# Latent attention scores as split fp32r products, with a stacked rotary part and a new step order

## The diff under test

The queries and keys of a pair are rounded to fp32r by ScalarE (`high_`), VectorE subtracts to get the rest (`low_`), and a score is three fp32r products for the 128 plain dimensions. The rotary part has 64 dimensions: for head `x` its rounded query lies on partitions `64x` to `64x+63` of `b_qp` and its rest on the other 64, and the rotary key, which lies twice on the 128 partitions, is split once; so the rotary part is two products over 128 partitions, with the key's rounded part and with its rest. The normed values are written over `b_ri` first. The steps' order is changed on all three engines, the 128-wide turned weights get a place of their own in the bank (`2 * P` on), the two reciprocals of a block are one instruction, and the outputs are copied out of `obank` by ScalarE and no longer by VectorE.

```diff
@@ TensorE
                         if k == 0:
-                            pe.wait_ge(q.b_normed, 5 * s)
-                            pe.wait_ge(q.b_rope, s)
-                        wait(pe, q.b_biased, 8 * (s - 1) + 2 * k)
-                        qb = slice(i * P, (i + 1) * P)
+                            pe.wait_ge(q.qk_split, B_QK + 6 * s)
+                        qb, keys = slice(i * P, (i + 1) * P), slice(0, LEN[i])
+                        (q_hi, q_lo), (k_hi, k_lo) = b_q[1 - par], b_k
                         for x in range(2):
-                            pe.matmul(scores[:, x, 0:LEN[i]], b_qn[:, 1 - par, x, qb], b_kn[:, 1 - par, x, 0:LEN[i]],
-                                      start=True, stop=False)
-                        for x in range(2):
-                            rows = slice(64 * x, 64 * x + 64)
-                            pe.matmul(scores[:, x, 0:LEN[i]], b_qp[rows, 1 - par, qb], b_kp[rows, 0:LEN[i]],
-                                      start=False, stop=True).then_inc(q.b_scored, 1)
+                            wait(pe, q.b_biased, 8 * (s - 1) + 2 * k - 1 + x)
+                            to = scores[:, x, keys]
+                            pe.matmul(to, q_hi[:, x, qb], k_hi[:, x, keys], start=True, stop=False)
+                            pe.matmul(to, q_hi[:, x, qb], k_lo[:, x, keys], start=False, stop=False)
+                            pe.matmul(to, q_lo[:, x, qb], k_hi[:, x, keys], start=False, stop=False)
+                            pe.matmul(to, b_qp[:, x, qb], b_kp_hi[:, keys], start=False, stop=False)
+                            pe.matmul(to, b_qp[:, x, qb], b_kp_lo[:, keys], start=False, stop=True).then_inc(q.b_scored, 1)
...
                             pe.wait_ge(q.b_weights, n + 1)
-                            wait(pe, q.b_tcopied, n - 1)
-                            turn_weights(b_sc[:, x, i, :], i, turn[:, x, :]).then_inc(q.b_turned, 1)
+                            if k < 3:
+                                wait(pe, q.b_tcopied, n - 1)
+                            to = turn[:, x, 2 * P:] if k == 3 else turn[:, x, :]
+                            turn_weights(b_sc[:, x, i, :], i, to).then_inc(q.b_turned, 1)
...
                 if s == 1:
-                    rotated_(0); sums(4, 0)
-                lin_(1); turn_(2, s - 2, late); score(0); lin_(2); lin_(3); sums(0)
-                turn_(3, s - 2, late); score(1); lin_(4); sums(1); product(0); score(2); sums(2); lin_(5)
-                product(1); turn_(0); sums(3); lin_(6); score(3); rotated_(); sums(4); turn_(1)
+                    rotated_(0); sums(4, 0); lin_(1); lin_(2); score(0); lin_(3)
+                else:
+                    lin_(1); turn_(2, s - 2, late); turn_(3, s - 2, late); score(0); lin_(2); lin_(3)
+                sums(0); score(1); lin_(4); sums(1); product(0); sums(2); score(2); lin_(5)
+                product(1); turn_(0); sums(3); score(3); lin_(6); sums(4); rotated_(); turn_(1)
@@ VectorE
-                            ve.wait_ge(q.b_exped, n + 1)
-                            ve.reciprocal(d, d).then_inc(q.b_recip, 1)
-                            ve.wait_ge(q.b_recip, n + 1)
+                            if x == 0:
+                                both = den[:, 0:8].rearrange("p (x i) -> p x i", x=2)[:, :, i]
+                                ve.wait_ge(q.b_exped, n + 2)
+                                ve.reciprocal(both, both).then_inc(q.b_recip, 1)
+                                ve.wait_ge(q.b_recip, 4 * (s - 1) + k + 1)
...
-                def output(x):
-                    if late:
-                        ve.wait_ge(q.b_pv, 2 * s - 3 + x)
-                        ve.tensor_copy(b_o[:, 2 * (s - 2) + x, :], obank[:, :]).then_inc(q.b_otaken, 1)
+                def low_(j):
+                    if proj:
+                        hi, lo = b_q[par] if j < 2 else b_k
+                        x = j % 2 if j < 2 else j - 3
+                        ve.wait_ge(q.qk_rounded, B_QK + 6 * s + B_QK_ORDER[j])
+                        ve.tensor_tensor(lo[:, x, :], b_ri[:, j, :], hi[:, x, :].bitcast(F32), ALU.subtract).then_inc(q.qk_split, 1)
+
+                def rope_lows():
+                    ve.wait_ge(q.qk_rounded, B_QK + 6 * s + 6)
+                    for x in range(2):
+                        rows, other = slice(64 * x, 64 * x + 64), slice(64 - 64 * x, 128 - 64 * x)
+                        ve.tensor_tensor(b_qp[other, x, :], b_rt[rows, 1, :], b_qp[rows, x, :].bitcast(F32), ALU.subtract)\
+                            .then_inc(q.qk_split, 1)
...
-                take_(0); take_(1); biased(0); square_split(0); take_(2); square_split(1); take_(3); weights_(0)
-                normed(0); biased(1); take_(4); square_split(2); first_half(0); output(0); first_half(1); biased(2)
-                square_split(3); normed(1); weights_(1); first_half(2, 3); take_(5); normed(2); output(1); square_split(4)
-                take_(6); first_half(4, 5); roped(); weights_(2); first_half(6, 7); biased(3); normed(3); normed(4)
-                weights_(3)
+                take_(0); square_split(0); take_(1); biased(0); square_split(1); take_(2); weights_(0)
+                take_(3); square_split(2); biased(1); normed(0); take_(4); square_split(3); normed(1); low_(0); first_half(0, 1)
+                biased(2); low_(1); weights_(1); first_half(2, 3); take_(5); square_split(4); normed(2); straight()
+                first_half(4, 5); biased(3); normed(3); take_(6); weights_(2); first_half(6, 7); low_(3); roped(); normed(4)
+                weights_(3); low_(4); rope_lows()
@@ ScalarE
+                def output(x):
+                    if late:
+                        ac.wait_ge(q.b_pv, 2 * s - 3 + x)
+                        ac.activation(b_o[:, 2 * (s - 2) + x, :], obank[:, :], ACT.Copy).then_inc(q.b_otaken, 1)
+
+                def high_(j):
+                    if proj:
+                        hi = b_q[par][0] if j < 2 else b_k[0]
+                        ac.wait_ge(q.b_normed, 5 * s + j + 1)
+                        wait(ac, q.b_scored, 8 * (s - 1 if j < 2 else s))
+                        ac.activation(hi[:, j % 2 if j < 2 else j - 3, :], b_ri[:, j, :], ACT.Copy).then_inc(q.qk_rounded, 1)
+
+                def rope_highs():
+                    if proj:
+                        ac.wait_ge(q.b_rope, s + 1)
+                        wait(ac, q.b_scored, 8 * s)
+                        for x in range(2):
+                            rows = slice(64 * x, 64 * x + 64)
+                            ac.activation(b_qp[rows, x, :], b_rt[rows, 1, :], ACT.Copy).then_inc(q.qk_rounded, 1)
...
-                squared(0); squared(1); turned(2, s - 2, late); exps(0); turned(3, s - 2, late); factor_(0)
-                squared(2); squared(3); first_half(0, 1); factor_(1); exps(1); first_half(2, 3); factor_(2); split(0)
-                first_half(4, 5); squared(4); turned(0); factor_(3); exps(2); first_half(6, 7); turned(1); factor_(4)
-                exps(3); split(1)
+                squared(0); squared(1); turned(2, s - 2, late); turned(3, s - 2, late); exps(0); squared(2); factor_(0)
+                squared(3); first_half(0, 1); exps(1); factor_(1); high_(0); squared(4); first_half(2, 3); output(0); high_(1); factor_(2)
+                exps(2); split(0); first_half(4, 5); output(1); turned(0); factor_(3); exps(3); first_half(6, 7); high_(3); factor_(4)
+                split(1); turned(1); high_(4); rope_highs()
```

More of the change, by code:

```diff
@@ L130 @@
 OUT_CHUNKS = (2, 3, 4, 5, 6, 0, 1, 7)
+B_QK = 2 * AH + 1
+B_QK_ORDER = {0: 1, 1: 2, 3: 3, 4: 4, 2: 6}
 def bucket_starts():
@@ L296, in build_program @@
         b_cq_hi = area_r("b_cq_hi", at, 4, S); at += 4 * S
-        b_kp = area(at, S); at += S
+        b_kp, b_kp_hi, b_kp_lo = area(at, S), area_r("b_kp_hi", 22 * S, S), area_r("b_kp_lo", at, S); at += S
         b_dsq = area(at, 7, S)
-        b_qn = area(at, 2, 2, S); at += 4 * S
-        b_kn = area(at, 2, 2, S); at += 4 * S
-        b_qp = area(at, 2, S); at += 2 * S
+        b_q = [(area_r(f"b_q_hi{y}", o, 2, S), area_r(f"b_q_lo{y}", o + 2 * S, 2, S)) for y, o in enumerate((12 * S, at))]; at += 4 * S
+        b_k = area_r("b_k_hi", at, 2, S), area_r("b_k_lo", at + 2 * S, 2, S); at += 4 * S
+        b_qp = area_r("b_qp", at, 2, S); at += 2 * S
         b_rt = area(at, 3, S); at += 3 * S
@@ L889, in b_step @@
                 if not proj and attn:
-                    early(0); turn_(2, s - 2, late); score(0); turn_(3, s - 2, late); product(0); score(1); product(1); early(1); score(2)
+                    early(0); turn_(2, s - 2, late); turn_(3, s - 2, late); score(0); product(0); score(1); product(1); early(1); score(2)
                     turn_(0); early(2); score(3); turn_(1); early(3); early(4)
@@ L1668, in normed @@
                         ve.wait_ge(q.b_factor, 5 * s + j + 1)
-                        dst = (b_qn[:, par, 0, :], b_qn[:, par, 1, :], b_rt[:, 0, :], b_kn[:, par, 0, :],
-                               b_kn[:, par, 1, :])[j]
```

(61 more changed lines are left out.)

## The computation

```python
def mla_attention(h, pos, w_dq, cq_norm, w_uq, q_nope_norm, q_pe_norm, w_o, k_nope, k_pe, v):
    c_q = rms_norm(h @ w_dq, cq_norm)
    q = (c_q @ w_uq).reshape(b, s, MLA_HEADS, MLA_QK_NOPE + MLA_QK_ROPE)     # 128 + 64
    q_nope = rms_norm(q[..., :MLA_QK_NOPE], q_nope_norm)
    q_pe = rotary(rms_norm(q[..., MLA_QK_NOPE:], q_pe_norm), pos)
    scale = (MLA_QK_NOPE + MLA_QK_ROPE) ** -0.5
    def block(args):
        i, qn, qp = args
        sc = (jnp.einsum('bqhd,bkhd->bhqk', qn, k_nope)
              + jnp.einsum('bqhr,bkr->bhqk', qp, k_pe)).astype(jnp.float32) * scale
        sc = jnp.where(causal_mask(i, s), sc, NEG_INF)
        a = jax.nn.softmax(sc, axis=-1)
        return jnp.einsum('bhqk,bkhv->bqhv', a.astype(v.dtype), v)
    ...
    return o.reshape(b, s, MLA_HEADS * MLA_V_DIM) @ w_o
```

## The kernel as it stood

| | before |
|---|---|
| median of three runs | 2226.89 us |
| profiled execution, its own time | 2226.47 us |
| span of the trace | 2224.7 us |
| TensorE matmul busy | 2183.1 us (98%) |
| VectorE busy | 1276.9 us (57%) |
| ScalarE busy | 945.7 us (43%) |
| GpSimd busy | 804.4 us (36%) |
| granted TensorE clock, mean | 0.994 |

### Its profile

The page is one execution under the profiler, slowest core; times in us unless marked ns, Lnnn a source line. Parts: engine busy times, 40 slices in busy tenths (PEclk is TensorE's granted clock), DMA queues, the critical chain, the costliest instruction groups (busy, mean ns, idle before and its releaser), DMA issues.

```text
span 2224.7 us, 25927 instructions
## 1 busy us (share of the span) xinstructions
PE 2183.1 (98%) x10008; PEld 1711.2 (77%) x10008; DVE 1276.9 (57%) x2198; ACT 945.7 (43%) x1558; POOL 804.4 (36%) x315
## 2 busy tenths in 40 slices
PE   8999999999999999999999999999999999999998
PEld 5777788888887767667888888887774688888887
DVE  6887665553258688773665562176967643333224
ACT  6676443333233566663344332233237532222224
POOL 1232444444443222113444444433330144444432
PEclk9999999999999999999999999999999999999999
DMA  8211333333222211112233333244310133233222
GB/s 281 67 58 53 93 95 98 102 95 104 95 93 78 72 48 39 39 33 90 96 99 95 95 105 103 90 125 165 112 60 11 38 95 95 95 99 109 91 100 85
DMA packets 58650, 199.97 MB, mean 90 GB/s; under 512 B 6720, under 2 KB 10320, under 8 KB 58528
## 3 DMA queue, kind: packets, MB, share of 16 engines
q1 hardware_dynamic: 57584, 196.21, 27.5%
q10 hardware_dynamic: 944, 2.11, 0.3%
HBM read 196.15 MB, written 7.38 MB: 91 GB/s over the span
## 4 chain that ended last, share of the span: by engine, by line
PE 88%; DVE 7%; ACT 2%; issue 1%; DMA 1%; POOL 0%; SPq 0%; DVEq 0%; ACTq 0%
PE lin L535 24%; PE lin L537 24%; PE lin L536 24%; PE obank L869 1%; PE scores L847 1%; PE turn L668 1%; PE scores L851 1%; PE stat L674 1%; PE scores L1070 1%; PE lin L586 1%; PE obank L748 1%; PE lin L588 1%; PE lin L587 1%; PE scores L705 1%; PE obank L1046 1%
## 5 line engine op out<-in xcount | busy, mean ns | idle before, releaser
L2540 POOL TENSOR_TENSOR w_lo<-slots,w_hi 128x1024 fp32r<-128x1024 f32 (+4 forms) x309 | 801.5, 2596 | 1395.9 <-ACT w_hi L2021 1395.9
L2021 ACT ACTIVATE w_hi<-slots 128x1024 fp32r<-128x1024 f32 (+4 forms) x312 | 347.0, 1113 | 576.9 <-DMA slots<-in_w_ffn_in 281.0
L535 PE MATMUL lin<-g_hi,w_hi 128*128 128x512 f32 x1400 | 550.0, 393 | 0.0
L537 PE MATMUL lin<-g_hi,w_lo 128*128 128x512 f32 x1400 | 545.0, 389 | 0.0
L536 PE MATMUL lin<-g_lo,w_hi 128*128 128x512 f32 x1400 | 544.9, 389 | 0.0
L535 PEld LDWEIGHTS lin<-g_hi,w_hi 128*128 128x128 f32 x1400 | 262.8, 188 | 59.3 <-issue 5.0
L536 PEld LDWEIGHTS lin<-g_lo,w_hi 128*128 128x128 f32 x1400 | 262.8, 188 | 55.8 <-issue 1.7
L537 PEld LDWEIGHTS lin<-g_hi,w_lo 128*128 128x128 f32 x1400 | 262.7, 188 | 54.7
L1255 DVE TENSOR_TENSOR h<-lin,h 128x512 f32<-128x512 f32 x72 | 49.7, 690 | 306.1 <-PE lin L537 296.9
L536 PE MATMUL lin<-f_lo,w_hi 128*128 128x512 f32 x528 | 205.4, 389 | 0.0
L535 PE MATMUL lin<-f_hi,w_hi 128*128 128x512 f32 x528 | 205.4, 389 | 0.0
(11 more groups left out here) (479 smaller groups left out, 3526.9 us busy)
## 6 DMA issues: line engine op xcount, KB each, us to landing
slots<-in_w_ffn_in SPq DMA_DIRECT2D x132, 512.0 KB, 3.5
slots<-in_w_ffn_out SPq DMA_DIRECT2D x48, 704.0 KB, 4.0
slots<-in_w_ple SPq DMA_DIRECT2D x24, 640.0 KB, 3.8
slots<-in_w_a_qkv SPq DMA_DIRECT2D x24, 512.0 KB, 3.6
slots<-in_w_c_in SPq DMA_DIRECT2D x21, 512.0 KB, 3.6
slots<-in_w_b_wo SPq DMA_DIRECT2D x16, 512.0 KB, 3.5
slots<-in_w_b_pair SPq DMA_DIRECT2D x8, 768.0 KB, 4.2
slots<-in_w_a_wo SPq DMA_DIRECT2D x16, 256.0 KB, 2.6
```

The costliest lines, as they stand in the source:

```text
L535: pe.matmul(bank[:, parity, :], hi, x_hi, start=k == 0, stop=False)
L537: mm = pe.matmul(bank[:, parity, :], lo, x_hi, start=False, stop=k == len(rhs) - 1)
L2021: ac.activation(w_hi[:, slot, at_], slots[:, slot, at_], ACT.Copy).then_inc(q.hi_made, 1)
L2540: po.tensor_tensor(w_lo[:, slot, at_], slots[:, slot, at_], w_hi[:, slot, at_].bitcast(F32), ALU.subtract).then_inc(q.weights_split, 1)
```

## On the chip

The kernel now needs 1.4% more time.

The change made the kernel slower: 2257.68 us median (2255.45 to 2257.80, four runs) against 2226.69 us (2221.76 to 2227.26, four runs, three of which gave the 2226.89 us above) before, a ratio of 1.0139 with a 95% interval of 1.0126 to 1.0152. The prediction was 2218.5 us.

The account below looks back on a forecast made before the run. TensorE was taken to set the length of eight 32 us attention steps. Saving 12 us, less 4 and 3 us of losses, gave some 5 to 12 us, taken as 8.5: 2218.5 us, range 2209 to 2229.

Parts of the forecast that it names:

- TensorE's saving: TensorE's score products in a latent attention step: ten fp32r replace four fp32, about 1.5 us a step, 12 us in eight.
- The four groups: Score groups 512, 384, 256 and 128 wide: 0.57 us less for the widest, others shrinking with columns; about 1.4 us a step.
- the switches from fp32 to fp32r: TensorE: first fp32r product after an fp32 one has a pitch of 0.34 us instead of 0.23; some switches go.
- The waits of a step: TensorE waiting for VectorE and ScalarE, in program order and nine tenths full: 0.2 to 0.5 us a step.
- The first pair: Step 1: third product waits for a bank VectorE frees only behind the rotary subtractions; about 3 to 4 us lost once.
- The last projection step: Seventh projection step, eight more operations on each of VectorE and ScalarE: may lose a little; no size given.
- The other side: Late splits and ScalarE's evictions make VectorE and ScalarE the limit; steps wait 2 us or more: 2231 us; no separate chance.

## Afterwards

### Why the prediction was wrong

**The main cause.** The changed kernel is slower because GpSimd's weight subtractions now stall VectorE at two places where TensorE waits for it. In each of the middle steps one norming takes 2.89 us instead of 0.75 and one square's split 3.55 to 3.83 us instead of 0.69, while a GpSimd subtraction of 2.6 or 3.5 us is under way; TensorE then waits 2.35 us for the first score block, about 0.57 us for the last turned block and 0.4 to 0.7 us for a sum. With GpSimd's subtractions for these weights cut to 64 columns, and nothing taken from VectorE's and ScalarE's lists, the changed kernel took 2219.28 us instead of 2257.68, and a step 29.86 us instead of 35.57. The same cut in the kernel before took a step only from 32.05 to 31.62 us. And with the cut undone and only ScalarE's one operation that releases the second subtraction moved behind the rotary roundings, the changed kernel took 2236.07 us. So for the norming it is shown that the place in the order decides; for the square's split the new order and the fuller lists of both engines were not told apart.

The Trainium skill, page "SBUF — State Buffer", section "Who interferes with whom", says that a VectorE instruction with two inputs in SBUF contends with a GpSimd instruction that reads SBUF, that the port pair they share is an exclusive lock, and that the order of issue decides who blocks. By that rule the trace agrees: the stalled operations of the changed kernel's middle steps have two SBUF inputs, began 0.2 to 0.5 us after the GpSimd subtraction and ended about 0.5 us after it; and in the kernel before, a copy out of PSUM that began 0.84 us into a subtraction of 3.5 us took its usual 0.69 us. The stalled 128-wide scaling of the kernel before (2.37 us) reads one tensor and one number for each partition; the sentence on two inputs doesn't speak of it.

**TensorE's saving** was forecast as 1.5 us a step and is 31.62 - 29.86 = 1.76 us, from the two kernels with the cut. This term was right, but not in its parts. The four groups were to give back 0.57 us and less in step with their columns; they went from 2.87, 2.23, 1.59 and 0.96 us to 2.37, 1.75, 1.20 and 1.06, so the 128-wide group grew. Together that is 1.3 us, and the other 0.5 us, by subtraction, lie in what stands between the groups, the switches from fp32 to fp32r among them. The new products shrink with their columns down to 256; the 128-wide ones don't:

```profile
885.24 0.33 PE L856 MATMUL scores<-b_kp_lo,b_qp 128*128 128x384 f32 x1
885.41 0.33 PE L852 MATMUL scores<-b_k_hi,b_q_hi 128*128 128x384 f32 x1
...
891.46 0.28 PE L853 MATMUL scores<-b_k_lo,b_q_hi 128*128 128x256 f32 x1
891.58 0.28 PE L854 MATMUL scores<-b_k_hi,b_q_lo 128*128 128x256 f32 x1
...
897.39 0.27 PE L852 MATMUL scores<-b_k_hi,b_q_hi 128*128 128x128 f32 x1
897.50 0.28 PE L853 MATMUL scores<-b_k_lo,b_q_hi 128*128 128x128 f32 x1
```

These lines of the changed kernel's TensorE show 0.17, 0.12 and 0.11 us from one start to the next, for 384, 256 and 128 columns.

**The waits of a step** were forecast as 0.2 to 0.5 us. This is the step that failed. It compared sums: 27.3 us of VectorE work and 26.3 us of ScalarE work in a step of 30.5 us. The sums were about right (28.6 and 25.6 us in one step of the changed kernel), and with GpSimd's stalls gone no wait was left in the middle steps, so the load was no obstacle. But VectorE's busy time holds stalls, some 5 us of the 28.6 (with the stalls gone it was 23.75), and the argument treated it as work that can stand anywhere. The trace of the kernel before already had them, a 128-wide scaling of 2.37 us among others of 0.28, and what had to be asked was which operation of the new order would stand there. TensorE's waits came to 3.3 to 3.6 us a step, and GpSimd's work cost 5.71 us a step, the lowered clock included.

**The clock** had no term. In the kernel before, the granted clock was 1.00 in this stage; after waits such as 0.56 and 2.34 us it fell in five of six steps, and six to eight products were 0.43 us apart instead of 0.23. With nine discarded products in the wait, the products behind it stayed at 0.23 us and the kernel took 2249.60 us, 1.0 us less a step. The Trainium skill, page "TensorE: Matmul & The Clock Gate", section "HAM oscillation — how this bites in real kernels", describes this pattern, a wait in each round of a loop that sends the array back to half clock; by that rule the trace agrees in five of the six steps, with 0.43 us at one level and 0.23 at the other, and not in the sixth.

**The first pair** was forecast to lose 3 to 4 us, because its third product needs a bank that VectorE frees only behind the rotary rests. The mechanism was right:

```profile
763.32 0.39 PE L539 MATMUL lin<-b_cq_hi,w_hi 128*128 128x512 f32 x1
...
769.04 0.77 PE L539 MATMUL lin<-b_cq_hi,w_hi 128*128 128x512 f32 x1 [4.88 <-DVE arena L1642]
...
770.46 0.63 PE L539 MATMUL lin<-b_cq_hi,w_hi 128*128 128x512 f32 x1
```

```profile
764.47 2.27 DVE L1689 TENSOR_TENSOR b_k_lo<-arena,b_k_hi 128x512 fp32r<-128x512 f32 x1 [0.70 <-ACT b_k_hi L2337]
766.77 1.40 DVE L1695 TENSOR_TENSOR b_qp<-arena,b_qp 64x512 fp32r<-64x512 f32 x2
768.21 0.69 DVE L1642 TENSOR_TENSOR arena<-lin,lnr 128x512 f32<-128x512 f32 x1
```

The wait is 4.88 us on the timeline of the changed kernel's TensorE, since the key's rest (764.47 on VectorE's) is stalled as well, 2.27 us instead of 0.69; with GpSimd's subtractions cut short it is 3.59 us, as forecast. From the first rotary product to the score block of step 2 the changed kernel takes 48.71 us and the kernel before 35.89: 12.8 us more. So the price of the first pair was too low. With GpSimd's subtractions cut short in both kernels the stretches are 41.46 and 34.10 us, so 7.4 us are lost there even without them: the 3.59 us, a wait of 1.88 us for a norm's logarithm on ScalarE that the forecast didn't have, and slow clock behind the first wait (769.04 to 774.30 in the changed kernel). The other 5.4 us go with GpSimd's subtractions.

**The last projection step**, with eight more operations each on VectorE and ScalarE, was to "lose a little". The step behind it takes 37.88 us instead of 32.53. With the pair weights' subtractions cut short it still takes 36.87 us, but the weights split there belong to the output projection and were not cut: GpSimd's 2.79 us stall the norming for 2.83 us, and TensorE waits 2.56 and 2.35 us as in the changed kernel. With the one release moved behind the rotary roundings the norming takes 0.74 us, the waits are 0.86 and 2.35 us, and the step takes 33.66 us. So 4.2 of the 5.4 us go with that one operation's place, here too; what is left is the late chain.

**The other side** named in the prediction, waits of 2 us or more in each step, is what happened, but it was priced at 2231 us, with waits of 2 us alone. They were 3.3 us and more, and the clock and the two ends came on top: 2257.68 us.

**What stays open.** The saving itself bought nothing over the whole kernel: with GpSimd's subtractions cut short in both, the changed kernel took 2219.28 us (one run) and the kernel before 2219.59 us. The 9 us that its middle steps win are lost at the two ends. No kernel separated the two stalls fully; the one that moved one subtraction gives 2.98 us a step to that, and leaves 2.73 us to the other by subtraction from the kernel with both cut. Scores with the old evictions on VectorE were not tried, nor was step 1 in its old order. The 5 us that come back behind the stage are hardly the change's: that stretch is 1236.7 us in the trace of the kernel before, but 1232.7 us in the trace of the same kernel with the cut, and 1231.7 us in the changed one.

### What to carry to other kernels

When an in-order list is rearranged, don't compare busy sums only: find the stalls in it (operations whose duration is far above that of their kind), find what the other engine was doing then, and ask on which operation of the new order they will fall and who waits for that operation. Keep the release of a GpSimd operation away from a chain on VectorE that TensorE waits for; moving one such release gave back some 20 of the 31 us here. And price a TensorE wait at more than its length: on average 1.0 us of lowered clock a step came on top of waits of 3.3 to 3.6 us.

### What was not expected of the hardware

The fp32r products of 128 columns were 0.11 us apart, like those of 256 columns (0.12 us), so the 128-wide score block of ten products takes 1.06 us (896.88 to 897.94). The group of four fp32 products that it replaces took 0.96 us.

Waits of about 0.57 and 2.35 us, with only 0.5 us of work between them, were followed by a fall of the granted clock from 2.4 to 1.2 GHz for about 3 us in most steps (877.5 to 880.5 in one), and even 1.25 and 0.47 us were, in a step of the kernel without the stacked rotary parts. But it is not a fixed price. Waits of 0.59 and 2.35 us in one step of the changed kernel left the clock at 1.00, and so did 0.86 and 2.35 us in the kernel with the release moved. A single wait of 1.09 us left it too; one of 1.88 us was followed by a fall in the changed kernel (784.40) and by none in the kernel with GpSimd's subtractions cut short (781.19).
